# Order of chunks, first convolution taps, memory's lower parts and the parameters' transfer in the projection stage of a hybrid block

## The chip, the cores and the metric

The kernel runs on one Trainium2 chip, on all 8 cores at once, each with its own program instance and no exchange between cores. The metric is the device time in microseconds of the slowest core. TensorE (PE in the profile) multiplies, VectorE (DVE) and ScalarE (ACT) work elementwise, GpSimd (POOL) does little here, SyncE (SP) issues the transfers.

## The reference

One residual block over 1024 positions of width 1024, with a memory of 256 rows. Only what matters here:

```python
u = rmsnorm(h, norm_g)
b_a, c_a, xin_a, z_a, val_b, gate_b, z_b, q_x, z_x, g_a, g_b, g_x = split(u @ w_in)
ya = (silu(z_a) * b_a * causal_dwconv(c_a * xin_a, conv_a_w)) @ w_out_a        # 3 taps
yb = causal_dwconv(val_b * sigmoid(gate_b), conv_b_w) + conv_b_b               # 31 taps
yb = (silu(z_b) * silu(layernorm(yb))) @ w_out_b
k, v = split(rmsnorm(mem, mem_norm_g) @ w_kv)
yx = (silu(z_x) * softmax(q_x k^T / 16) v) @ w_out_x                           # 4 heads
h = h + (sigmoid(g_a) * ya + sigmoid(g_b) * yb + sigmoid(g_x) * yx) @ w_o
out = rmsnorm(h, final_g)
```

All of it is float32.

## The kernel before

**Tiling.** Each core owns 128 of the 1024 positions and a halo of 30 in front of them. Every core streams all the weights, as 72 chunks of 128 x 2048 values (1 MB each); CHUNK_ORDER is their order and CHUNK_AT gives a chunk's number. A chunk is named (kind, n, h): columns' half n, and half h of the inner dimension; for the paired kinds (gate, val, c_a, x_a) it is two blocks of 128 columns over the whole inner dimension, so that four pairs j = 0 to 3 make a kind. In the kernel before chunks 0 to 7 are gate and val in turns, 8 and 9 the first half tile of g_a, 10 and 11 that of k, 12 and 13 g_a's second, 14 and 15 k's second, 16 to 23 v and q in turns, 24 to 35 c_a, x_a and z_a in turns.

**Split products.** A float32 product is made from rounded parts. ScalarE rounds a chunk (L572, w_hi <- raw, in round_to), VectorE subtracts (L826, raw_low <- raw, w_hi, in split_to), and TensorE multiplies the upper part with both parts of the activations and the lower part with the upper one: for g_a 8 matmuls of 512 columns (L1139, L1140) and 4 (L1145); for pair chunks 16 of 316 columns (L1175) and 16 of 158 (L1183); for k 32 of 256 columns (L1208, L1209) and 16 (L1215, in key_tile). c_a and x_a are multiplied unsplit. The memory gets parts of its own: ScalarE makes mem_hi (L641, mem_round) and VectorE mem_lo (L896, mem_rest), eight blocks of each, in two groups of four during pairs j = 2 and 3. k and v need all of them.

**Transfers.** SyncE issues them all, in one queue: x, the halo, chunks 0 to 5, mem_columns, chunk 6, param (148 KB: taps, biases, gains of the layer norm), chunks 7 to 12, mem_rows, and the rest. Eight buffers hold chunks; a chunk is issued when the one eight before it is multiplied (chunk_done).

**glu.** For each pair j ScalarE copies the lower product of gate out (L650, gate_low), VectorE adds (L908), ScalarE takes the sigmoid (L660); the same for val (L658, L915), and VectorE multiplies them (L918, glu). Before each such step the engines first round or subtract some chunks ahead (pair_ready, tile_ready with `ahead`).

**The long convolution.** 31 taps on 8 channel blocks. The first 20 taps are products of ScalarE (160 of them: tap 0 writes conv_b itself with the bias, L552; taps 1 to 19 write tap_products, L558), which VectorE adds a whole tap at a time (L799, 19 adds, in add_products). The last 11 taps are VectorE's own (88 of them, L815, in taps); they wait for the eight of tap 0. How many of each are done behind each chunk's rounding or lower part is written out in a table, from chunk CONV_FROM on:

```python
CONV_FROM = CHUNK_AT["k", 0, 0]
PER_CHUNK = {"g_a": (4, 2), "k": (8, 6), "v": (9, 4), "q": (3, 1), "c_a": (8, 5), "x_a": (8, 5), "z_a": (3, 1)}
```

VectorE may add tap t only when products_by(chunk) says that ScalarE has made it.

**Behind glu.** ScalarE rounds up to chunk 10 (`round_to(CHUNK_AT["g_a", 0, 0] + 2)`) and then, with the first eight products behind chunk 10's rounding, goes on. VectorE makes lower parts up to chunk 9 before glu's last product, and up to `end_of("k", n) + 3` behind it, before k_lo (L843). TensorE:

```python
            pe.wait_ge(val_summed, PAIRS - 1)
            part("g_a", 0, 0)
            part("g_a", 0, 1)
            pe.wait_ge(gate_summed, PAIRS)
            pe.wait_ge(mem_lo_done, KB)
            key_tile(0)
            tile("g_a", 1)
            pe.wait_ge(val_summed, PAIRS)
            key_tile(1)
```

Of the kernel before, what the change touches and what calls it, by code (L numbers as in the profile page):

```python
# [15 lines left out]
P = 128  # L16
D = 1024
S = 1024
MEM = 256
KB = D // P  # L20
# [17 lines left out]
TILE_BLOCKS = COLS // P  # L38
CHUNK_KB = KB // 2
# [5 lines left out]
RAW_SLOTS = 8  # L45
SPLIT_SLOTS = 4
MEMORY_AT = 6
MEMORY_ROWS_AT = 13


# [11 lines left out]
def in_turns(*kinds):  # L62
    return [(kind, n, h) for n, h in HALVES for kind in kinds]


def one_tile(kind, n):
    return [(kind, n, h) for h in range(2)]


def tiles(*kinds):  # L70
# [3 lines left out]

CHUNK_ORDER = (in_turns("gate", "val") + one_tile("g_a", 0) + one_tile("k", 0) + one_tile("g_a", 1) + one_tile("k", 1)
               + in_turns("v", "q") + in_turns("c_a", "x_a", "z_a")
               + tiles("b_a", "z_b", "z_x") + in_turns("out_a", "g_x")
               + [("g_b", 0, 0), ("g_b", 0, 1), ("g_b", 1, 0), ("out_x", 0, 0), ("g_b", 1, 1), ("out_x", 0, 1),  # L80
# [36 lines left out]


ACT_TAPS = 20
CONV_FROM = CHUNK_AT["k", 0, 0]  # L120
PER_CHUNK = {"g_a": (4, 2), "k": (8, 6), "v": (9, 4), "q": (3, 1), "c_a": (8, 5), "x_a": (8, 5), "z_a": (3, 1)}
PER_CHUNK_LATER = (4, 2)


def conv_steps(c):

    kind, n, h = CHUNK_ORDER[c]
    steps = [PER_CHUNK[key] for key in ((kind, n, h), (kind, n), kind) if key in PER_CHUNK] + [PER_CHUNK_LATER]
    return steps[0] if c >= CONV_FROM else (0, 0)


def products_by(c):

    return sum(conv_steps(n)[0] for n in range(c + 1))

# [16 lines left out]
def build(nc, x_own, x_halo, mem, mem_channels, weights, params, final_g, out):  # L154
# [3 lines left out]
    with ctx:  # L158
# [323 lines left out]
        @block.sync  # L482
        def _(sp):
            def load(c):
                slot, before, _ = RAW_PLACES[c]
                if before is not None:
                    sp.wait_ge(chunk_done, before + 1)
                elif slot == RAW_SLOTS:

                    sp.wait_ge(b_turned, 2)  # L490
                elif slot > RAW_SLOTS:

                    sp.wait_ge(ln_squares_summed, 1)
                sp.dma_start(raw_chunk(c), weights[c]).then_inc(raw_loaded[slot], 16)

            sp.dma_start(x_gains[:], x_own).then_inc(own_loaded, 16)
            sp.dma_start(halo_rows[0:HALO, :], x_halo).then_inc(halo_loaded, 16)

            sp.dma_start(raw[:, 0, first_half], weights[0][:, first_half]).then_inc(first_half_loaded, 16)
            sp.dma_start(raw[:, 0, second_half], weights[0][:, second_half]).then_inc(raw_loaded[0], 16)  # L500
            for c in range(1, MEMORY_AT):
                load(c)
            sp.dma_start(mem_columns[:], mem_channels).then_inc(mem_channels_loaded, 16)
            load(MEMORY_AT)
            sp.dma_start(param[:], params).then_inc(param_loaded, 16)
            for c in range(MEMORY_AT + 1, MEMORY_ROWS_AT):
                load(c)
            for b in range(MB):
                sp.dma_start(mem_rows[:, b, :], mem[b * P:(b + 1) * P, :]).then_inc(mem_loaded[b], 16)
            for c in range(MEMORY_ROWS_AT, CHUNKS):  # L510
                load(c)

            sp.wait_ge(pv_done, 1)
            sp.dma_start(final_gain[:], final_g.to_broadcast([P, D])).then_inc(final_loaded, 16)
            for i, cols in enumerate(RIGHT_COLS):
                sp.wait_ge(out_ready[1], i + 1)
                sp.dma_start(out[:, cols], out_rows[:, cols]).then_inc(out_stored, 16)
            sp.wait_ge(out_stored, 2 * 16)
# [19 lines left out]
        def _(act):  # L538
# [23 lines left out]
            def round_to(c):  # L562

                while rounded[0] <= min(c, CHUNKS - 1):
                    n = rounded[0]
                    if n in SPLIT_AT:
                        m = SPLIT_AT[n]
                        wait_loaded(act, n)

                        if m >= SPLIT_SLOTS:  # L570
                            act.wait_ge(chunk_done, SPLIT_CHUNKS[m - SPLIT_SLOTS] + 1)
                        act.activation(w_hi[:, m % SPLIT_SLOTS, :], raw_chunk(n), ACT.Copy).then_inc(hi_done, 1)  # L572
                    rounded[0] += 1
                    multiply_taps(conv_steps(n)[0])

            def tile_ready(kind, n, ahead=3):
                round_to(end_of(kind, n) + ahead)
                act.wait_ge(chunk_done, end_of(kind, n) + 1)
# [66 lines left out]
            for j in range(PAIRS):  # L645
# [12 lines left out]
                act.activation(val[:], main[:, pair_banks("val", j), WIN:2 * WIN], ACT.Copy).then_inc(val_low_done, 1)  # L658
                act.wait_ge(gate_summed, j + 1)
                act.activation(gate[:], gate[:], ACT.Sigmoid).then_inc(gate_done, 1)  # L660
            round_to(CHUNK_AT["g_a", 0, 0] + 2)


            for n in range(2):
                tile_ready("g_a", n, 3 - n)
                act.activation(merged[:, half(n)], one_bank("g_a", n), ACT.Sigmoid).then_inc(g_a_done, 1)
                tile_ready("k", n)
                act.activation(in_two(k_hi, n), two_banks("k", n), ACT.Copy).then_inc(k_hi_done, 1)
                if n == 1:
                    mem_norm()  # L670
# [111 lines left out]
        def _(dve):  # L782
# [109 lines left out]
            def mem_rest(f):  # L892
                for i in range(2):
                    at = 2 * f + i
                    dve.wait_ge(mem_hi_done, 2 * f + 2)
                    dve.scalar_tensor_tensor(out=mem_lo[:, at, :], in0=mem_columns[:, at, :],  # L896
                                             scalar=gains[:, KB + at:KB + at + 1], in1=mem_hi[:, at, :].bitcast(F32),
                                             op0=ALU.mult, op1=ALU.subtract).then_inc(mem_lo_done, 1)


            for j in range(PAIRS):
                ahead = min(j + 1, 2)
                pair_ready("gate", j, ahead)
                dve.wait_ge(gate_low_done, j + 1)

                if j >= 1:
                    dve.wait_ge(glu_done, j)
                dve.tensor_tensor(gate[:], main[:, pair_banks("gate", j), 0:WIN], gate_low[:],  # L908
                                  ALU.add).then_inc(gate_summed, 1)
                if j >= 2:  # L910
                    mem_rest(2 * j - 4)
                    mem_rest(2 * j - 3)
                pair_ready("val", j, ahead)
                dve.wait_ge(val_low_done, j + 1)
                dve.tensor_tensor(val[:], main[:, pair_banks("val", j), 0:WIN], val[:], ALU.add).then_inc(val_summed, 1)  # L915
                dve.wait_ge(val_summed, j + 1)
                dve.wait_ge(gate_done, j + 1)
                dve.tensor_tensor(glu[:, PAIR * j:PAIR * j + PAIR, :], val[:], gate[:], ALU.mult).then_inc(glu_done, 1)  # L918
            split_to(CHUNK_AT["g_a", 0, 0] + 1)

            dve.wait_ge(glu_done, PAIRS)
            dve.wait_ge(param_loaded, 16)


            for n in range(2):
# [198 lines left out]
        def _(pe):  # L1124
# [70 lines left out]
                                         start=at == 0 and b == 0, stop=at == KB - 1 and b == PAIR - 1)  # L1195
                last.then_inc(chunk_done, 1)

            def key_tile(n):

                for h in range(2):  # L1200
                    c = CHUNK_AT["k", n, h]
                    blocks_of = [(k, b) for k in range(CHUNK_KB) for b in range(TILE_BLOCKS)]
                    pe.wait_ge(hi_done, SPLIT_AT[c] + 1)
                    for k, b in blocks_of:
                        at = h * CHUNK_KB + k
                        hi, _ = parts(c, k, slice(b * P, (b + 1) * P))
                        into = main[:, bank["k", n] + b // 2, b % 2 * MEM:(b % 2 + 1) * MEM]
                        pe.matmul(into, hi, mem_hi[:, at, :], start=at == 0 and b % 2 == 0, stop=False)  # L1208
                        pe.matmul(into, hi, mem_lo[:, at, :], start=False, stop=False)  # L1209
                    pe.wait_ge(lo_done, SPLIT_AT[c] + 1)  # L1210
                    for k, b in blocks_of:
                        at = h * CHUNK_KB + k
                        _, lo = parts(c, k, slice(b * P, (b + 1) * P))
                        into = main[:, bank["k", n] + b // 2, b % 2 * MEM:(b % 2 + 1) * MEM]
                        last = pe.matmul(into, lo, mem_hi[:, at, :], start=False, stop=at == KB - 1 and b % 2 == 1)  # L1215
                    last.then_inc(chunk_done, 1)

            def turn_rows(rows, n):

# [69 lines left out]
                pair_chunk("val", j)  # L1289


            pe.wait_ge(val_summed, PAIRS - 1)
            part("g_a", 0, 0)
            part("g_a", 0, 1)
            pe.wait_ge(gate_summed, PAIRS)
            pe.wait_ge(mem_lo_done, KB)
            key_tile(0)
            tile("g_a", 1)
            pe.wait_ge(val_summed, PAIRS)
            key_tile(1)  # L1300
            for n in range(2):
                if n == 0:
                    pe.wait_ge(g_a_done, 2)
# [195 lines left out]
```

## Time and profile before

| | |
|---|---|
| median of 3 runs | 278.68 us (277.86 to 279.06) |
| the profiled execution's own time | 278.43 us |
| its span, slowest core (core 2) | 276.4 us |
| spans of the eight cores | 274.5 to 276.4 us |
| TensorE busy | 264.4 us, 1558 matmuls |
| VectorE busy | 245.0 us, 291 instructions |
| ScalarE busy | 224.7 us, 351 instructions |
| transfers | 79.71 MB, mean 288 GB/s |

The span is from the first to the last instruction of one core; the time of a run has some 2 us more around it. Busy times are sums over the span of core 2. Matmuls overlap in the pipeline, so two following ones can each be listed longer than the distance between their starts; where a step is costed, the distance of starts is the better measure. A bracket behind a row of a timeline holds the idle time of the engine in front of it and what ended it.

### The profile page before, as it was taken

The page shows a single profiled execution, that of the slowest core. Times are in us where ns is not written, and L with a number is a line of the kernel's source. Part 1 is how long each engine was busy: PE and PEld are TensorE (multiplying, and loading weights), DVE is VectorE, ACT ScalarE, POOL GpSimd, SP SyncE. Part 2 cuts the span into 40 slices and gives each one's busy share as a digit, 9 for nine tenths or more (in the row PEclk, how much of TensorE's full clock was granted, in tenths as well). Part 3 has the DMA queues.
Part 4 walks back from the last instruction along what each step waited for, and adds up shares of the span by engine and source line. Part 5 has one row for each costly group of instructions (what it writes and reads, how often), then busy time and mean ns, then how long its engine had stood idle before and what let it go on. Part 6 is the DMA issues. An engine that isn't in the chain of part 4 may idle for free.

```text
span 276.4 us, 4137 instructions; the slowest of 8 cores (274.5 to 276.4 us)
## 1 busy us (share of the span) xinstructions
PE 264.4 (96%) x1558; PEld 231.6 (84%) x1558; DVE 245.0 (89%) x291; ACT 224.7 (81%) x351; POOL 12.5 (5%) x10
## 2 busy tenths in 40 slices
PE   8799998999999999999999999999999999999991
PEld 8699997798996887899999888888787888887881
DVE  3676749989999999999999999999898997999974
ACT  5779469699999999899979787779979978775362
POOL 1000000000000000000000000000000042054000
PEclk9889999999999999999999999999999999999998
DMA  6999999999998988999999999979999999999502
GB/s 145 341 312 341 327 340 339 326 339 332 334 334 273 277 229 252 224 263 324 267 320 307 302 338 315 340 219 273 318 326 335 340 337 330 347 338 337 116 0 76
DMA packets 11872, 79.71 MB, mean 288 GB/s; under 512 B 1327, under 2 KB 1839, under 8 KB 2637
## 3 DMA queue, kind: packets, MB, share of 16 engines
q1 hardware_dynamic: 11709, 79.26, 90.4%
q8 instruction: 12, 0.20, 0.3%
q10 hardware_dynamic: 144, 0.20, 0.2%
q14 instruction: 7, 0.06, 0.1%
HBM read 78.93 MB, written 0.52 MB: 287 GB/s over the span
## 4 chain that ended last, share of the span: by engine, by line
DVE 46%; PE 21%; issue 16%; ACT 12%; DMA 3%; DVEq 1%; SPq 0%; ACTq 0%
DVE raw_low L826 19%; DVE conv_b L799 8%; PE main L1175 6%; DVE conv_b L815 6%; ACT w_hi L572 5%; PE main L1183 5%; DMA raw<-weights 3%; PE main L1145 2%; PE main L1139 2%; PE main L1140 2%; DVE conv_a L948 1%; ACT tap_products L558 1%; ACT conv_b L725 1%; ACT conv_b L552 1%; DVE v_lo L934 1%
## 5 line engine op out<-in xcount | busy, mean ns | idle before, releaser
L826 DVE TENSOR_TENSOR raw_low<-raw,w_hi 128x2048 fp32r<-128x2048 f32 x57 | 130.7, 2314 | 7.4 <-ACT w_hi L572 7.2
L572 ACT ACTIVATE w_hi<-raw 128x2048 fp32r<-128x2048 f32 x57 | 107.8, 1911 | 15.2 <-PE main L1145 8.3
L1139 PE MATMUL main<-w_hi,u_parts 128*128 128x512 f32 x128 | 51.2, 400 | 0.0
L1140 PE MATMUL main<-w_hi,u_parts 128*128 128x512 f32 x128 | 50.3, 393 | 0.0
L558 ACT ACTIVATE tap_products<-glu,param 128x128 f32<-128x128 f32 x152 | 47.0, 395 | 3.3 <-DVE conv_b L799 3.2
L1145 PE MATMUL main<-raw_low,u_parts 128*128 128x512 f32 x120 | 32.9, 395 | 0.7 <-DVE raw_low L826 0.6
L1194 PEld LDWEIGHTS main<-u,raw 128*128 128x128 f32 x256 | 29.2, 191 | 0.4
L1194 PE MATMUL main<-u,raw 128*128 128x130 f32 x256 | 29.3, 275 | 0.0
L1139 PEld LDWEIGHTS main<-w_hi,u_parts 128*128 128x128 f32 x128 | 24.1, 188 | 5.1
L1140 PEld LDWEIGHTS main<-w_hi,u_parts 128*128 128x128 f32 x128 | 24.1, 188 | 5.0
L1145 PEld LDWEIGHTS main<-raw_low,u_parts 128*128 128x128 f32 x120 | 22.4, 188 | 6.5 <-DVE raw_low L826 1.5
L815 DVE SCALAR_TENSOR_TENSOR conv_b<-glu,param,conv_b 128x128 f32<-128x128 f32 x88 | 25.3, 347 | 2.8 <-ACT conv_b L552 0.9
L799 DVE TENSOR_TENSOR conv_b<-conv_b,tap_products 128x1024 f32<-128x1024 f32 x19 | 23.2, 1222 | 1.0
L1175 PE MATMUL main<-u_parts,w_hi 128*128 128x316 f32 x128 | 21.6, 321 | 1.8 <-DVE w_hi L872 1.4
L1175 PEld LDWEIGHTS main<-u_parts,w_hi 128*128 128x128 f32 x128 | 19.6, 197 | 2.3 <-DVE w_hi L872 1.6
L1183 PE MATMUL main<-u_parts,raw_low 128*128 128x158 f32 x128 | 15.7, 277 | 1.3 <-DVE raw_low L826 1.3
L1183 PEld LDWEIGHTS main<-u_parts,raw_low 128*128 128x128 f32 x128 | 15.6, 196 | 1.6 <-DVE raw_low L826 1.6
L529 POOL TENSOR_TENSOR y_b_lo<-conv_b,y_b_hi 128x512 fp32r<-128x512 f32 x2 | 5.2, 2626 | 223.2 <-ACT y_b_hi L749 223.2
L1208 PE MATMUL main<-mem_hi,w_hi 128*128 128x256 f32 x64 | 15.1, 279 | 0.0
L1209 PE MATMUL main<-mem_lo,w_hi 128*128 128x256 f32 x64 | 15.1, 279 | 0.0
L1139 PE MATMUL main<-w_hi,mem_hi 128*128 128x512 f32 x32 | 12.7, 398 | 0.0
L1140 PE MATMUL main<-w_hi,mem_lo 128*128 128x512 f32 x32 | 12.7, 396 | 0.0
(213 smaller groups left out, 397.6 us busy)
## 6 DMA issues: line engine op xcount, KB each, us to landing
raw<-weights SPq DMA_DIRECT2D x65, 1024.0 KB, 13.8
raw_after_a<-weights SPq DMA_DIRECT2D x3, 1024.0 KB, 16.6
raw_after_taps<-weights SPq DMA_DIRECT2D x3, 1024.0 KB, 17.9
raw<-weights SPq DMA_DIRECT2D x2, 512.0 KB, 8.7
mem_columns<-mem_channels SPq DMA_DIRECT2D x1, 1024.0 KB, 23.6
mem_rows<-mem SPq DMA_DIRECT2D x2, 512.0 KB, 21.8
x_gains<-x_own SPq DMA_DIRECT2D x1, 520.0 KB, 3.5
final_gain<-final_g SPq DMA_DIRECT2D x1, 512.0 KB, 19.1
```

The lines of the kernel that those rows point to most:

```text
L558: act.activation(tap_products[:, tap % 2, c, :], window, ACT.Copy, scale=weight).then_inc(tap_multiplied, 1)
L572: act.activation(w_hi[:, m % SPLIT_SLOTS, :], raw_chunk(n), ACT.Copy).then_inc(hi_done, 1)
L799: dve.tensor_tensor(conv_b[:], conv_b[:], tap_products[:, tap % 2, :, :], ALU.add).then_inc(tap_added, 1)
L815: dve.scalar_tensor_tensor(out=conv_b[:, c, :], in0=glu[:, c, tap:tap + TOK], scalar=param[:, at:at + 1], in1=conv_b[:, c, :], op0=ALU.mul ...
L826: dve.tensor_tensor(w_lo(n), raw_chunk(n), w_hi[:, m % SPLIT_SLOTS, :].bitcast(F32), ALU.subtract).then_inc(lo_done, 1)
L1139: pe.matmul(into, rows_hi[:, at, rows], hi, start=at == 0, stop=False)
L1140: pe.matmul(into, rows_lo[:, at, rows], hi, start=False, stop=False)
L1145: last = pe.matmul(into, rows_hi[:, at, rows], lo, start=False, stop=at == KB - 1)
L1175: pe.matmul(into, w_hi[:, slot, cols], u_parts[:, at, :], start=at == 0, stop=False)
L1183: last = pe.matmul(into, w_lo(c)[:, cols], u_hi[:, at, :], start=False, stop=at == KB - 1)
L1194: last = pe.matmul(into[:, b, :], raw_chunk(c)[:, cols], u[:, at, :], start=at == 0 and b == 0, stop=at == KB - 1 and b == PAIR - 1)
L1208: pe.matmul(into, hi, mem_hi[:, at, :], start=at == 0 and b % 2 == 0, stop=False)
```

## The change

Chunks 8 to 15 come as g_a, k, g_a, k and so on, half tile by half tile, and TensorE multiplies them in that order: k's first half directly behind g_a's first, each with its waits. The table of taps starts one chunk later in stream order (chunk 10, now g_a's second half), with the first 8 products and 5 own taps taken out of it and put directly behind glu on both engines. ScalarE does its 8 there before it rounds chunk 10, which it did ahead of them before. During pairs 2 and 3 VectorE makes the lower parts of chunks 7 and 9 in front of memory's lower parts, not behind them. The transfer of the parameters moves from behind chunk 6 to behind chunk 8. No instruction's work is changed.

```diff
+PARAMS_AT = 9
-CHUNK_ORDER = (in_turns("gate", "val") + one_tile("g_a", 0) + one_tile("k", 0) + one_tile("g_a", 1) + one_tile("k", 1)
+CHUNK_ORDER = (in_turns("gate", "val") + in_turns("g_a", "k")
                + in_turns("v", "q") + in_turns("c_a", "x_a", "z_a")
...
-CONV_FROM = CHUNK_AT["k", 0, 0]
-PER_CHUNK = {"g_a": (4, 2), "k": (8, 6), "v": (9, 4), "q": (3, 1), "c_a": (8, 5), "x_a": (8, 5), "z_a": (3, 1)}
+FIRST_STEPS = (8, 5)
+CONV_FROM = CHUNK_AT["g_a", 0, 1]
+PER_CHUNK = {"g_a": (4, 3), "k": (8, 5), "v": (8, 4), "q": (3, 1), "c_a": (8, 5), "x_a": (8, 5), "z_a": (3, 1)}
...
 def products_by(c):
-    return sum(conv_steps(n)[0] for n in range(c + 1))
+    return FIRST_STEPS[0] + sum(conv_steps(n)[0] for n in range(c + 1))
...
             sp.dma_start(mem_columns[:], mem_channels).then_inc(mem_channels_loaded, 16)
-            load(MEMORY_AT)
+            for c in range(MEMORY_AT, PARAMS_AT):
+                load(c)
             sp.dma_start(param[:], params).then_inc(param_loaded, 16)
-            for c in range(MEMORY_AT + 1, MEMORY_ROWS_AT):
+            for c in range(PARAMS_AT, MEMORY_ROWS_AT):
                 load(c)
...
-            round_to(CHUNK_AT["g_a", 0, 0] + 2)
+            multiply_taps(FIRST_STEPS[0])
             for n in range(2):
-                tile_ready("g_a", n, 3 - n)
+                tile_ready("g_a", n, 2)
...
                 if j >= 2:
+                    split_to(CHUNK_AT[("val", *HALVES[j])] + 2)
                     mem_rest(2 * j - 4)
                     mem_rest(2 * j - 3)
-                pair_ready("val", j, ahead)
+                pair_ready("val", j, min(ahead, 4 - j))
...
-            split_to(CHUNK_AT["g_a", 0, 0] + 1)
             dve.wait_ge(glu_done, PAIRS)
             dve.wait_ge(param_loaded, 16)
+            split_to(CHUNK_AT["k", 0, 0])
+            taps(FIRST_STEPS[1])
...
-            pe.wait_ge(val_summed, PAIRS - 1)
-            part("g_a", 0, 0)
-            part("g_a", 0, 1)
-            pe.wait_ge(gate_summed, PAIRS)
-            pe.wait_ge(mem_lo_done, KB)
-            key_tile(0)
-            tile("g_a", 1)
-            pe.wait_ge(val_summed, PAIRS)
-            key_tile(1)
+            for n in range(2):
+                pe.wait_ge(val_summed, PAIRS - 1 + n)
+                part("g_a", n, 0)
+                pe.wait_ge(gate_summed, PAIRS)
+                pe.wait_ge(mem_lo_done, KB)
+                key_part(n, 0)
+                part("g_a", n, 1)
+                key_part(n, 1)
```

key_part(n, h) is one turn of key_tile's loop over h, unchanged.

## Rows read from the trace of the kernel before

**Rows 1.** The profile's page, parts 1 (busy) and 4 (chain by engine).

```profile
PE 264.4 (96%) x1558; PEld 231.6 (84%) x1558; DVE 245.0 (89%) x291; ACT 224.7 (81%) x351; POOL 12.5 (5%) x10
...
DVE 46%; PE 21%; issue 16%; ACT 12%; DMA 3%; DVEq 1%; SPq 0%; ACTq 0%
```

**Rows 2.** A stretch of core 2: length, busy (instructions) by engine, clock, DMA share, GB/s.

```profile
53.70:82.00 28.30, 28.30 (x219) 27.18 (x218) 26.83 (x39) 28.30 (x59) 0.00 (x0) 1.00 1.00 335
```

**Rows 3.** Timeline of TensorE, core 2: start, us, engine, line, operation.

```profile
35.82 1.91 PE L1183 MATMUL main<-u_parts,raw_low 128*128 128x158 f32 x16
...
39.91 1.91 PE L1183 MATMUL main<-u_parts,raw_low 128*128 128x158 f32 x16
...
45.49 2.02 PE L1183 MATMUL main<-u_parts,raw_low 128*128 128x158 f32 x16 [1.32 <-DVE raw_low L826]
47.34 0.44 PE L1139 MATMUL main<-w_hi,u_parts 128*128 128x512 f32 x1
...
49.23 1.07 PE L1145 MATMUL main<-raw_low,u_parts 128*128 128x512 f32 x4
50.14 0.39 PE L1139 MATMUL main<-w_hi,u_parts 128*128 128x512 f32 x1
...
52.79 1.20 PE L1145 MATMUL main<-raw_low,u_parts 128*128 128x512 f32 x4 [0.64 <-DVE raw_low L826]
...
84.38 1.20 PE L1145 MATMUL main<-raw_low,mem_hi 128*128 128x512 f32 x4 [0.56 <-DVE raw_low L826]
```

**Rows 4.** Timeline of ScalarE, core 2: chunks 6 and 7, first products, chunk 11.

```profile
34.25 1.92 ACT L572 ACTIVATE w_hi<-raw 128x2048 fp32r<-128x2048 f32 x1 [3.73 <-DMA raw<-weights]
38.49 1.92 ACT L572 ACTIVATE w_hi<-raw 128x2048 fp32r<-128x2048 f32 x1 [2.32 <-DMA raw<-weights]
...
53.69 3.19 ACT L552 ACTIVATE conv_b<-glu,param 128x128 f32<-128x128 f32 x8 [2.43 <-DVE glu L918]
56.79 1.90 ACT L572 ACTIVATE w_hi<-raw 128x2048 fp32r<-128x2048 f32 x1
```

**Rows 5.** Timeline of VectorE, core 2.

```profile
40.81 0.49 DVE L908 TENSOR_TENSOR gate<-main,gate_low 128x316 f32<-128x316 f32 x1 [2.32 <-ACT gate_low L650]
41.55 1.68 DVE L896 SCALAR_TENSOR_TENSOR mem_lo<-mem_columns,x_gains,mem_hi 128x256 fp32r<-128x256 f32 x4 [0.25 <-ACT mem_hi L641]
43.15 2.28 DVE L826 TENSOR_TENSOR raw_low<-raw,w_hi 128x2048 fp32r<-128x2048 f32 x1
...
52.66 0.48 DVE L915 TENSOR_TENSOR val<-main,val 128x316 f32<-128x316 f32 x1
...
53.69 2.29 DVE L826 TENSOR_TENSOR raw_low<-raw,w_hi 128x2048 fp32r<-128x2048 f32 x1
...
82.04 2.28 DVE L826 TENSOR_TENSOR raw_low<-raw,w_hi 128x2048 fp32r<-128x2048 f32 x1
```

**Rows 6.** Spans by core: one of the seven others.

```profile
core 5: 275.4 us, clock 0.996
```

**Rows 7.** Timeline of ScalarE, core 5: chunk 7's rounding.

```profile
37.35 1.92 ACT L572 ACTIVATE w_hi<-raw 128x2048 fp32r<-128x2048 f32 x1 [1.94 <-DMA raw<-weights]
```

**Rows 8.** The page, part 6: transfers, KB each, median us from issue to landing.

```profile
raw<-weights SPq DMA_DIRECT2D x65, 1024.0 KB, 13.8
...
param<-params SPq DMA_DIRECT2D x1, 148.0 KB, 26.7
```

**Rows 9.** VectorE's groups by line, 53.7 to 82.0 us: busy, mean ns, idle before.

```profile
L826 DVE TENSOR_TENSOR raw_low<-raw,w_hi 128x2048 fp32r<-128x2048 f32 x6 | 13.7, 2289 | 0.2
L815 DVE SCALAR_TENSOR_TENSOR conv_b<-glu,param,conv_b 128x128 f32<-128x128 f32 x28 | 7.9, 347 | 1.3 <-ACT conv_b L552 0.9
L799 DVE TENSOR_TENSOR conv_b<-conv_b,tap_products 128x1024 f32<-128x1024 f32 x4 | 4.9, 1223 | 0.1
```

**Rows 10.** Stretch 12.0 to 15.5 us, cores 2 and 0; columns as in rows 2.

```profile
12.00:15.50 3.50, 3.25 (x14) 3.12 (x14) 2.65 (x4) 2.95 (x6) 0.00 (x0) 0.52 1.00 337
...
12.00:15.50 3.50, 3.43 (x24) 2.83 (x23) 2.75 (x4) 1.62 (x6) 0.00 (x0) 1.00 0.97 309
```

More of the change, by code:

```diff
@@ L1196, in whole_pair, with key_part @@
                 last.then_inc(chunk_done, 1)
[L1198 to L1216, printed above, removed]
+            def key_part(n, h):
+                c = CHUNK_AT["k", n, h]
+                blocks_of = [(k, b) for k in range(CHUNK_KB) for b in range(TILE_BLOCKS)]
+                pe.wait_ge(hi_done, SPLIT_AT[c] + 1)
+                for k, b in blocks_of:
+                    at = h * CHUNK_KB + k
+                    hi, _ = parts(c, k, slice(b * P, (b + 1) * P))
+                    into = main[:, bank["k", n] + b // 2, b % 2 * MEM:(b % 2 + 1) * MEM]
+                    pe.matmul(into, hi, mem_hi[:, at, :], start=at == 0 and b % 2 == 0, stop=False)
+                    pe.matmul(into, hi, mem_lo[:, at, :], start=False, stop=False)
+                pe.wait_ge(lo_done, SPLIT_AT[c] + 1)
+                for k, b in blocks_of:
+                    at = h * CHUNK_KB + k
+                    _, lo = parts(c, k, slice(b * P, (b + 1) * P))
+                    into = main[:, bank["k", n] + b // 2, b % 2 * MEM:(b % 2 + 1) * MEM]
+                    last = pe.matmul(into, lo, mem_hi[:, at, :], start=False, stop=at == KB - 1 and b % 2 == 1)
+                last.then_inc(chunk_done, 1)
             def turn_rows(rows, n):
```

## The prediction

> **What bounds the kernel now.** I read the page's busy times and its chain first: TensorE is busy 96% of the span, and yet the chain that ended last runs 46% over VectorE and 21% over TensorE [rows 1]. Matmuls are nearly gapless, but what releases them is mostly VectorE. Then the stretch behind the change: from 53.7 to 82.0 us TensorE and ScalarE are busy all the time and VectorE for 26.83 of 28.30 us [rows 2]. The three engines are level there, and none has slack to take up a delay.
>
> Next, where TensorE waits [rows 3]. Pair chunks follow each other at 4.09 us (35.82 to 39.91). Chunk 7's lower part would be due at 44.00 and starts at 45.49: 1.49 us lost. An upper part of g_a takes 1.89 (47.34 to 49.23), so chunk 9 wants its lower part at 50.14 + 1.89 = 52.03 and gets it at 52.79: 0.76 lost. Chunk 16 waits another 0.56 at 84.38.
>
> Why chunk 7 is late: ScalarE stands 2.32 us for its transfer and rounds it at 38.49 [rows 4]. Only behind that comes gate_low, so VectorE stands 2.32 us too, adds gate at 40.81, makes memory's four lower parts from 41.55, and only at 43.15 chunk 7's [rows 5]. The other cores hint that this chain carries through to the end: on core 5 the span is 275.4 against core 2's 276.4 [rows 6], and chunk 7 is rounded at 37.35 against 38.49 [rows 7].
>
> **The change, part by part.** Nothing is added or dropped: 160 products, 88 own taps, 19 adds, the same matmuls and transfers. Everything is a matter of order, and each engine takes its instructions in the order written.
>
> *Parameters behind chunk 8.* Chunks 7 and 8 no longer have 148 KB in front of them [rows 8]. By bytes that is 0.144 of a 1 MB chunk, whose 1.05 MB take 3.13 us at 335 GB/s [rows 2]: 0.45 us. The other bound: chunks 6 and 7 were both waited for, 4.24 us apart [rows 4], and 4.24 - 3.13 = 1.1. I take 0.9, nearer the measured pair, since 128 small pieces cost more than their bytes. The parameters themselves are wanted at 52 us only, so their own delay is free, and all that queues behind chunk 8 on SP keeps its place in the bytes.
>
> *Chunk 7's lower part in front of memory's.* VectorE's walk, with steps from rows 5 (memory's four 1.6, 41.55 to 43.15, their 1.68 less an overlap of 0.08 with the next; so a lower part 2.2 by its 2.28 and gate 0.4 by its 0.49; val and glu 1.03, 52.66 to 53.69): gate at 40.81 - 0.9 = 39.9; chunk 7's lower part 40.3 to 42.5; memory's to 44.1; val, glu to 45.1; chunk 8 to 47.3; gate to 47.7; chunk 9, now k's, to 49.9; memory's last four to 51.5; val and glu to 52.5. So the 1.49 at chunk 7 is gone: its lower part starts at 44.00, and TensorE is done with chunk 8 at 44.00 + 3.74 + 0.91 = 48.65 (45.49 to 49.23, and to 50.14).
>
> *k's first half in second place.* It waits for all eight of memory's lower parts, at 51.5, 2.85 us after TensorE is free. Before, g_a's second half lay between, and memory's were done at 50.45 (52.66 less a lower part). **This is the new wait**, and behind it on TensorE queue all later chunks. 2.2 us of it are chunk 9's lower part, which now stands in front of memory's on VectorE.
>
> *The first taps.* Before, ScalarE rounded chunk 10 ahead of glu; while it did eight products (53.69 to 56.79) VectorE made chunk 10's lower part, and then stood for 0.9 [rows 4, 5, 9]. Now the products come first: 52.5 to 55.6, then the rounding of chunk 10 to 57.5. VectorE has only its five taps meanwhile, and these need all eight products: it is empty from 52.5 to 55.7, works 1.4, and starts chunk 10's lower part at 57.5, where it was 53.69.
>
> *What that is worth.* VectorE from chunk 10's lower part to chunk 16's: 53.69 to 82.04, 28.35 us [rows 5]; in it 6 lower parts, 4 adds, one k_lo and 28 taps, with 1.3 us idle in front of taps [rows 9]. The new order has 6, 4, one and 24. Off come the 0.9 idle, 0.2 in front of chunk 11 (its rounding, begun at 56.79, ended at 58.7), and four taps at 0.26 (six take 1.6): 26.2. Chunk 16's lower part starts at 57.5 + 26.2 = 83.7 against 82.04: **+1.6**. TensorE waited for exactly this one before (0.56), so it takes the shift over. The first half of v, the next work with VectorE nearly always busy, has the same taps and adds as before, and of TensorE's 12.0 us without work in the whole span [rows 1] little is left behind it to give back.
>
> TensorE's own sum says nearly the same: it waits 2.85 for memory, 0.3 for chunk 10's rounding (k's first half is done at 51.5 + 5.6 = 57.1; 5.6 is 48 matmuls where g_a's 2.8 is 12, from the four by four of both), 0.45 for its lower part: 3.6 against 1.49 + 0.76, +1.35. The Trainium skill (Trainium Kernel Development and Optimization, Performance Expectations) calls matmul busy time a bad metric and points to weight loads. Those are busy 27.18 of 28.30 us [rows 2]; by that rule TensorE is the bound of this stretch, and the sum would be +1.35 and not +1.6.
>
> *What is covered.* Chunk 17's transfer is issued when chunk 9 is done, some 3 us later than before (57.1, k's half being the longer). The DMA engines are full there (share 1.00) [rows 2], so it stands behind earlier chunks either way, and from 57.1 to its rounding near 83 it has 26 us where a chunk takes 13.8 from issue to landing [rows 8]: I cost it at nothing. What loses this cover is a landing more than 10 us late. By chunk 23 both orders have made 88 products, and 49 taps against 48, so conv_a and the layer norm see nothing.
>
> The sum: span 276.4 + 1.6 = 278.0, this execution's own time 278.43 + 1.6 = 280.0. The median of the runs shown is 0.25 above it: **280.3 us**. With the parameters at 0.45 or 1.1 it is 280.75 or 280.1. (A measurement of this kernel can tell about 0.5%, 1.4 us.)
>
> **Rivals.** *The clock falls in the new wait.* Core 2's granted clock averages 0.52 from 12.0 to 15.5 us, its lower level, right behind a wait of TensorE; core 0 keeps 1.00 at the same place [rows 10]. A wait of 2.85 us could do the same. Half speed for 3.5 us makes k's first half 1.75 later, of which 0.75 is taken up by the two waits at chunk 10, and VectorE's 83.7 hides most of the rest: at most 1.0, 281.3 us. The Trainium skill (TensorE: Matmul & The Clock Gate, Part 1) has 1.2 GHz as the idle state and 2.4 as the busy one; by that rule the slowest of eight cores would likely be one that fell. Against it: the waits at 45 and 52 us, if shorter, are followed by 1.00 [rows 2].
>
> *VectorE starts earlier.* The 2.32 us in front of gate could go whole, not 0.9 of them, if chunk 7 loses its lag behind chunk 6. Everything is then 1.4 earlier: +0.2, 278.9 us, no change. For it: landings here are uneven, 37.35 on core 5 [rows 7]. Against it: by the 3.13 us of its own bytes chunk 7 can't follow 34.25 before 37.4, which is 1.1 earlier, unless chunk 6 comes earlier too.
>
> *Alternating pays.* g_a's halves cost TensorE 2.8 us and k's 5.6, for the same rounding and lower part; in turns they even out the demand, so the waits at chunks 9 and 16 vanish beside that at 7: 0.76 + 0.56 + 1.49 = 2.8 us. This decides from the point where memory's lower parts come less than 1.3 us after TensorE is free: then -1.5, 277.2 us, faster. Against it are the 2.2 us of chunk 9's lower part in front of them, and VectorE's 3.2 us with nothing to do.
>
> **How the numbers follow.** Forecast 0.45; the clock's rival 0.15; VectorE earlier, or slack that I don't see, 0.28; alternating pays 0.12. Of the first two, with bounds 279.6 to 281.8, five sixths lie above 280.07: slower 0.50, and what is left of them goes to no change, 0.38; faster 0.12. The range 278.4 to 281.7 leaves out the faster case and the last of the clock's.
>
> **What would show it.** TensorE idle 2 to 3.5 us in front of k's first half, released by mem_lo; no wait at chunk 7's lower part; VectorE idle some 3 us in front of its first taps; chunk 10's lower part near 57.5 and chunk 16's near 83.7. I am wrong if the wait in front of k is under 1.3 us, or if chunk 16's lower part starts by 82 though chunk 10's is late.

## The result and the profile after

The changed kernel takes 280.83 us (median of 20 runs), the kernel before 278.61 (20 runs): **ratio 1.0068, interval 1.0056 to 1.0081**, some 1.9 us slower. (In five of the changed kernel's 20 runs, at 295 us and more, one die ran at a lower clock; such runs, of any kernel, are left out of the ratios, and the median of the other 15 is 280.39.) The prediction was 280.3 us, slower by 0.6%.

The profiled execution took 280.9 us, its slowest core, now core 3, 278.9. The span of each core and its mean granted clock:

```profile
core 0: 277.4 us, clock 0.983
core 1: 277.2 us, clock 0.989
core 2: 277.9 us, clock 0.984
core 3: 278.9 us, clock 0.983
core 4: 277.4 us, clock 0.981
core 5: 277.7 us, clock 0.988
core 6: 276.3 us, clock 0.994
core 7: 277.9 us, clock 0.987
```

The cores do not start this stage at the same moment, so I compare on each core **the distance from the start of chunk 7's rounding to the first matmul of c_a** (chunk 24), called the chain below. Distances to a lower part are to its start, too. In the kernel before it is 116.83 - 38.49 = 78.34 on core 2, and 78.3 to 78.5 on all eight; after the change it is 80.9 to 81.5. Behind c_a nothing moved: from there to the first matmul of out_a (the first of ya's output product) it is 75.27 in both.

The page of after, its busy times and slices of the clock and of two engines:

```profile
PE 266.6 (96%) x1558; PEld 233.9 (84%) x1558; DVE 244.8 (88%) x291; ACT 225.0 (81%) x351; POOL 12.5 (4%) x10
...
DVE  2677659589999999999999999999889896999974
ACT  4878569499999999799998886789979978676352
...
PEclk9999999689999999999999999999999999999998
```

VectorE has done the same work in a longer span, and the clock shows a dip in the eighth slice that the kernel before has not.

TensorE of after, core 3, timeline (compare [rows 3]; code lines are 3 or 4 further down):

```profile
39.23 1.91 PE L1187 MATMUL main<-u_parts,raw_low 128*128 128x158 f32 x16
40.98 2.54 PE L1179 MATMUL main<-u_parts,w_hi 128*128 128x316 f32 x16
43.36 1.91 PE L1187 MATMUL main<-u_parts,raw_low 128*128 128x158 f32 x16
47.84 1.18 PE L1149 MATMUL main<-raw_low,u_parts 128*128 128x512 f32 x4 [0.60 <-DVE raw_low L829]
52.06 0.55 PE L1211 MATMUL main<-mem_hi,w_hi 128*128 128x256 f32 x1 [3.04 <-issue]
58.54 1.68 PE L1218 MATMUL main<-mem_hi,raw_low 128*128 128x256 f32 x13
```

Chunk 7's lower part (43.36) follows chunk 6's at 4.13 us, without a wait: the first gain is there. Instead TensorE stands 3.04 us in front of k's first half. The profile puts the release down to "issue", which means that it shows nothing that was waited for, but VectorE's rows below say what it was: memory's last four lower parts end at 51.96. And k's first half, 5.6 us before the change, runs from 52.06 to 60.41.

VectorE of after, core 3 (compare [rows 5]):

```profile
40.39 0.49 DVE L911 TENSOR_TENSOR gate<-main,gate_low 128x316 f32<-128x316 f32 x1 [2.37 <-ACT gate_low L653]
40.79 2.28 DVE L829 TENSOR_TENSOR raw_low<-raw,w_hi 128x2048 fp32r<-128x2048 f32 x1
42.99 1.67 DVE L899 SCALAR_TENSOR_TENSOR mem_lo<-mem_columns,x_gains,mem_hi 128x256 fp32r<-128x256 f32 x4
...
48.09 2.28 DVE L829 TENSOR_TENSOR raw_low<-raw,w_hi 128x2048 fp32r<-128x2048 f32 x1
50.29 1.67 DVE L899 SCALAR_TENSOR_TENSOR mem_lo<-mem_columns,x_gains,mem_hi 128x256 fp32r<-128x256 f32 x4
51.88 0.48 DVE L919 TENSOR_TENSOR val<-main,val 128x316 f32<-128x316 f32 x1
52.39 0.49 DVE L922 TENSOR_TENSOR glu<-val,gate 128x316 f32<-128x316 f32 x1
56.23 1.40 DVE L818 SCALAR_TENSOR_TENSOR conv_b<-glu,param,conv_b 128x128 f32<-128x128 f32 x5 [3.35 <-ACT conv_b L555]
57.93 2.29 DVE L829 TENSOR_TENSOR raw_low<-raw,w_hi 128x2048 fp32r<-128x2048 f32 x1 [0.30 <-ACT w_hi L575]
...
83.90 2.28 DVE L829 TENSOR_TENSOR raw_low<-raw,w_hi 128x2048 fp32r<-128x2048 f32 x1
```

Gate comes at 40.39, 2.3 us behind chunk 7's rounding (40.81 - 38.49 before): the landing is earlier on the mean of the cores, the lag behind it is the same. Between glu and the first taps VectorE has nothing for 3.35 us, and 0.30 more for chunk 10's rounding. ScalarE is the other side of it, empty from glu's sigmoid to glu itself, then with the products in front of the rounding. It stood 2.43 us there before [rows 4] and stands 4.04 now, since chunk 10's rounding, which used to fill 1.9 us of that wait, comes behind the products:

```profile
38.07 1.91 ACT L575 ACTIVATE w_hi<-raw 128x2048 fp32r<-128x2048 f32 x1 [2.37 <-DMA raw<-weights]
...
52.91 3.19 ACT L555 ACTIVATE conv_b<-glu,param 128x128 f32<-128x128 f32 x8 [4.04 <-DVE glu L922]
56.01 1.89 ACT L575 ACTIVATE w_hi<-raw 128x2048 fp32r<-128x2048 f32 x1
```

Counted from chunk 7's rounding, chunk 16's lower part stood at 82.04 - 38.49 = 43.55 before and stands at 83.90 - 38.07 = 45.83 now: +2.3 on VectorE. That is its idle time: from gate's sum (40.81 before, 40.39 now) to chunk 16's lower part it was empty for 1.84 us before and is empty for 4.14 now. ScalarE, busy all the time in this stretch before [rows 2], is not what chunk 16 waits for: its rounding ends 3.1 us ahead of the lower part before, and 3.2 us after the change. To the first matmul of c_a it is +2.6 on core 1 (80.95) and +3.1 on core 3 (81.43), where it ends with this row of TensorE:

```profile
119.50 2.73 PE L1198 MATMUL main<-u,raw 128*128 128x130 f32 x23
```

The two cores differ in the stretch from 49 to 58 us; core 1 and then core 3, columns as in rows 2:

```profile
49.00:58.00 9.00, 8.02 (x58) 7.13 (x57) 5.30 (x12) 6.59 (x14) 0.00 (x0) 1.00 0.98 340
...
49.00:58.00 9.00, 5.96 (x29) 5.97 (x29) 5.31 (x13) 5.09 (x10) 0.00 (x0) 0.62 1.00 339
```

The numbers behind the length are the busy times (and instructions) of TensorE, its weight loads, VectorE, ScalarE and GpSimd, then the clock, the DMA share and GB/s. Core 1 keeps the full clock; core 3 (as cores 0 and 2) has 0.62 as its mean, cores 4, 6 and 7 have 0.81, core 5 has 1.00. The chain is 81.2 to 81.5 on the three with 0.62 and 80.91 to 80.95 on the other five.

### The profile page after: what moved, and what is told of

The parts are those of the page before. It is cut to its first block, busy times and chain, and to the rows that moved or that the text cites. A ratio compares the mean times of both kernels' runs of the same rounds, so it can differ in the third digit from the quotient of the medians.

```text
span 278.9 us, 4138 instructions; the slowest of 8 cores (276.3 to 278.9 us)
## 1 busy us (share of the span) xinstructions
PE 266.6 (96%) x1558; PEld 233.9 (84%) x1558; DVE 244.8 (88%) x291; ACT 225.0 (81%) x351; POOL 12.5 (4%) x10
## 4 chain that ended last, share of the span: by engine, by line
PE 58%; DMA 15%; DVE 11%; ACT 6%; issue 6%; SPq 3%; DVEq 0%; ACTq 0%
DMA raw<-weights 15%; PE main L1149 12%; PE main L1143 11%; PE main L1144 11%; PE main L1198 10%; DVE raw_low L829 6%; PE main L1211 3%; PE main L1212 3%; PE main L1218 3%; ACT w_hi L575 3%; SPq L496 2%; PE turn L1225 1%; ACT conv_b L728 1%; DVE raw_low_after_taps L829 1%; DVE raw_low_after_a L829 1%
## 5 line engine op out<-in xcount | busy, mean ns | idle before, releaser
L1179 PE MATMUL main<-u_parts,w_hi 128*128 128x316 f32 x128 | 20.4, 311 | 1.2 <-DVE w_hi L875 1.1
L1211 PE MATMUL main<-mem_hi,w_hi 128*128 128x256 f32 x64 | 17.7, 311 | 3.0 <-issue 3.0
L1179 PEld LDWEIGHTS main<-u_parts,w_hi 128*128 128x128 f32 x128 | 18.6, 188 | 1.6 <-DVE w_hi L875 1.2
L1212 PE MATMUL main<-mem_lo,w_hi 128*128 128x256 f32 x64 | 17.5, 307 | 0.0
L1211 PEld LDWEIGHTS main<-mem_hi,w_hi 128*128 128x128 f32 x64 | 14.0, 218 | 3.6 <-issue 3.4
L1212 PEld LDWEIGHTS main<-mem_lo,w_hi 128*128 128x128 f32 x64 | 14.0, 218 | 0.1
```

The source lines that it names most:

```text
L1179: pe.matmul(into, w_hi[:, slot, cols], u_parts[:, at, :], start=at == 0, stop=False)
```

## The experiments

Eleven kernels ran, each in five rounds against the kernel before on the same chip. "Chain" is the distance defined above, the middle of the eight cores and in brackets the largest; "chunk 16's lower part" is its distance from chunk 7's rounding; "6 to 7" is the distance between the roundings of chunks 6 and 7, mean of the eight.

| kernel | ratio to before (interval) | 6 to 7 | chunk 16's lower part | chain (largest) |
|---|---|---|---|---|
| before | 1 | 4.11 | 43.56 | 78.35 (78.48) |
| after | 1.0068 (1.0056 to 1.0081) | 3.50 | 45.85 | 80.94 (81.49) |
| params_alone | 0.9978 (0.9964 to 0.9992) | 3.25 | 43.56 | 78.34 (78.61) |
| low7_alone | 0.9991 (0.9977 to 1.0005) | 4.03 | 43.20 | 78.00 (78.53) |
| round10_first | 1.0048 (1.0024 to 1.0073) | 3.12 | 42.95 | 78.98 (81.53) |
| memory_first | 1.0065 (1.0045 to 1.0085) | 3.51 | 45.85 | 80.94 (81.49) |
| round10_level | 1.0031 (1.0002 to 1.0059) | 3.20 | 42.95 | 78.88 (80.35) |
| both_level | 0.9981 (0.9967 to 0.9994) | 3.51 | 42.95 | 78.27 (79.52) |
| clock_filled | 1.0050 (1.0032 to 1.0068) | 3.20 | 45.86 | 80.95 (81.00) |
| params_and_low7 | 0.9954 (0.9938 to 0.9970) | 3.41 | 43.20 | 78.02 (79.09) |
| turns_alone | 1.0002 (0.9988 to 1.0015) | 4.87 | 43.55 | 78.35 (78.45) |
| turns_params_low7 | 0.9963 (0.9948 to 0.9978) | 3.34 | 43.21 | 78.05 (78.37) |
| after_params_back | 1.0089 (1.0069 to 1.0110) | 3.66 | 45.86 | 80.94 (81.01) |

**params_alone**, from the kernel before:

```diff
-            load(MEMORY_AT)
+            for c in range(MEMORY_AT, PARAMS_AT):
+                load(c)
             sp.dma_start(param[:], params).then_inc(param_loaded, 16)
-            for c in range(MEMORY_AT + 1, MEMORY_ROWS_AT):
+            for c in range(PARAMS_AT, MEMORY_ROWS_AT):
```

> The kernel before with the parameters' transfer behind chunk 8 and nothing else. I look at two distances on each core: from chunk 6's rounding to chunk 7's (before: 3.44 to 4.81 us, mean 4.1) and from chunk 7's rounding to the first matmul of c_a (78.3 to 78.5 before, 80.9 to 81.5 after the change). Theory (VectorE's chain hangs on chunk 7's landing): the first distance falls by 0.5 to 0.9, the second stays at 78.4, the time falls by as much, ratio 0.997 to 0.998. Rival (parameters are too small to matter, landings scatter anyway): both unchanged, ratio 1.000.

Chunk 7 follows chunk 6 by 3.25 us and not 4.11, the chain is unchanged, and the ratio of 0.9978 is 0.6 us. The 0.9 us that I took for this were the right size for the landing; the time keeps 0.6 of them, by its interval 0.2 to 1.0.

**low7_alone**, from the kernel before:

```diff
+                if j == 2:
+                    split_to(CHUNK_AT[("val", *HALVES[j])] + 2)
                 if j >= 2:
                     mem_rest(2 * j - 4)
```

> The kernel before with chunk 7's lower part in front of memory's first four on VectorE, nothing else. Theory (VectorE is the bound): TensorE's wait at chunk 7's lower part (1.49 us) goes, but VectorE gains only the 0.25 us in front of memory's parts; from chunk 7's rounding to c_a's first matmul 78.1 (before 78.35), ratio 0.999. Rival (TensorE is the bound): 76.9, ratio 0.995.

The chain is 78.00, 0.35 less: VectorE's theory within 0.1 us, and far from 76.9. TensorE's wait at chunk 7 was removed and paid almost nothing: what it gained it waits for again at chunk 9's lower part, as on core 1:

```profile
50.85 1.20 PE L1147 MATMUL main<-raw_low,u_parts 128*128 128x512 f32 x4 [0.53 <-DVE raw_low L826]
```

The time alone (0.9991) could not have told it from no change.

**turns_alone**, from the kernel before, with key_part and TensorE's loop of the changed kernel:

```diff
-... one_tile("g_a", 0) + one_tile("k", 0) + one_tile("g_a", 1) + one_tile("k", 1)
+... in_turns("g_a", "k")
-CONV_FROM = CHUNK_AT["k", 0, 0]
+CONV_FROM = CHUNK_AT["g_a", 0, 1]
-PER_CHUNK = {"g_a": (4, 2), ...
+PER_CHUNK = {("g_a", 0, 1): (8, 6), "g_a": (4, 2), ...
-                tile_ready("g_a", n, 3 - n)
+                tile_ready("g_a", n, 2)
```

> The kernel before with the order of chunks alone changed: g_a and k in turns, TensorE's waits as in the changed kernel; chunk 10 is still rounded, and its lower part made, ahead of the first products and taps, and the counts of steps per place in the stream are those of before. Theory (VectorE is the bound and its sum is the same, only TensorE's waits change place): chunk 16's lower part 43.56 behind chunk 7's rounding as before, c_a's first matmul 78.4, ratio 0.999 to 1.001; the wait in front of k is under 1 us. Rival from the prediction (alternating evens out the demand and pays): 77.5 or less, ratio 0.997. Rival (k in second place costs of itself): 79.5 or more, ratio 1.004.

Chain 78.35, ratio 1.0002. Turns cost nothing and bring nothing here, so the rival "alternating pays" is out in this form.

**round10_first**, from the changed kernel:

```diff
-PER_CHUNK = {"g_a": (4, 3), ...
+PER_CHUNK = {("g_a", 0, 1): (0, 0), "g_a": (4, 3), ...
+            round_to(CHUNK_AT["g_a", 0, 1])
             multiply_taps(FIRST_STEPS[0])
...
-            split_to(CHUNK_AT["k", 0, 0])
+            split_to(CHUNK_AT["g_a", 0, 1])
             taps(FIRST_STEPS[1])
```

> The changed kernel, but chunk 10 is rounded ahead of the first eight products, and its lower part made ahead of the first five taps, as before the change; its share of (4, 3) steps is taken out of it and made up later. Theory (the 3.3 us in which VectorE is empty in front of its first taps is what costs): VectorE reaches chunk 11's lower part 3 us sooner, chunk 16's lower part stands 42.9 behind chunk 7's rounding (after the change 45.85), TensorE becomes the bound, c_a's first matmul is 78.6 behind chunk 7's rounding (after the change 80.9), ratio to the kernel before 0.998 to 1.001. Rival (the wait for memory's parts in front of k costs): still 80.9 or more, ratio 1.006.

VectorE, core 1, timeline:

```profile
51.26 2.29 DVE L830 TENSOR_TENSOR raw_low<-raw,w_hi 128x2048 fp32r<-128x2048 f32 x1
54.49 1.40 DVE L819 SCALAR_TENSOR_TENSOR conv_b<-glu,param,conv_b 128x128 f32<-128x128 f32 x5 [0.94 <-ACT conv_b L555]
56.30 2.29 DVE L830 TENSOR_TENSOR raw_low<-raw,w_hi 128x2048 fp32r<-128x2048 f32 x1 [0.41 <-ACT w_hi L575]
```

The 3.35 us without work are 0.94 again, chunk 16's lower part stands at 42.95 (42.9 expected), and six cores have a chain of 78.8 to 79.3. Of the 2.9 us at chunk 16, 2.3 are VectorE's idle time, back at 1.84 us; the other 0.6 are the three own taps that this kernel leaves out in front of chunk 16. The chain gains 2.15 us (80.93 to 78.78). The ratio missed, at 1.0048, for two reasons that the profile names. From c_a to out_a it takes 76.4 us on six cores, where the kernel before and the changed one take 75.27: the steps left out of chunk 10 are paid for there. And cores 4 and 7 have chains of 81.53 and 80.36: their clock fell in TensorE's wait. Core 4, in three stretches:

```profile
48.00:50.70 2.70, 0.90 (x4) 0.38 (x3) 2.70 (x3) 2.70 (x7) 0.00 (x0) 1.00 0.98 337
50.70:57.50 6.80, 5.17 (x24) 5.21 (x25) 5.80 (x12) 5.55 (x10) 0.00 (x0) 0.50 0.97 336
57.50:62.00 4.50, 4.50 (x33) 4.19 (x32) 4.01 (x5) 4.50 (x10) 0.00 (x0) 1.00 1.01 337
```

A stretch with 0.90 us of work in 2.70, then 6.8 us at 0.50. The chains of these two cores are 1.6 and 2.8 us longer than 78.77, where TensorE is the bound, against at most 0.6 in the changed kernel.

**round10_level**, from round10_first:

```diff
-PER_CHUNK = {("g_a", 0, 1): (0, 0), ... "q": (3, 1), ...
+PER_CHUNK = {("g_a", 0, 1): (0, 0), ... "q": (4, 2), ...
```

> As round10_first, with the steps taken out of chunk 10 made up before c_a begins: q's four chunks have (4, 2) instead of (3, 1). In round10_first the distance from chunk 7's rounding to c_a's first matmul was 78.8 as forecast, but from there to the first matmul of out_a it was 76.4 where all other kernels have 75.3. Theory (four products and taps too few by chunk 23 were paid for in the stage of c_a): 78.8 to 79.2 and 75.3, ratio to the kernel before 0.998 to 1.001. Rival (something else in the later stage costs 1.1 us): 76.4 stays, ratio 1.004.

From c_a to out_a it is 75.27 again: the 1.1 us were the missing steps. With the steps made up by chunk 23, the chain is still 2.1 us shorter than the changed kernel's on the cores that keep their clock. And TensorE is the bound there: on core 1 the chain of work that ended last runs over TensorE's lines alone from chunk 7 to c_a. Three cores (0, 3, 7) have 80.1 to 80.35 by the clock, the other five 78.8 to 78.9, which goes with a ratio of 1.0031 (from four executions), above what was expected: I had left the clock out of that forecast.

**memory_first**, from the changed kernel:

```diff
-                if j >= 2:
+                if j == 2:
                     split_to(CHUNK_AT[("val", *HALVES[j])] + 2)
+                if j >= 2:
                     mem_rest(2 * j - 4)
...
-                pair_ready("val", j, min(ahead, 4 - j))
+                pair_ready("val", j, ahead)
```

> The changed kernel, but memory's last four lower parts stand in front of chunk 9's lower part on VectorE, as before the change. Theory (VectorE is the bound up to chunk 16): the wait in front of k falls from 2.9 us to 0.7, but VectorE's sum is the same, and c_a's first matmul stays 80.9 behind chunk 7's rounding; what falls is only the clock's part (0.3 to 0.5 us on cores that had lost it for 6.8 us), ratio to the kernel before 1.005 to 1.007. Rival (TensorE's wait is the cost): 78.7, ratio 0.998 to 1.000.

The middle of the chains, and chunk 16's lower part, are as in the changed kernel to 0.01 us. TensorE's wait in front of k has only moved on, to the rounding of chunk 10; core 0:

```profile
56.12 0.50 PE L1144 MATMUL main<-w_hi,u_parts 128*128 128x512 f32 x1 [2.26 <-ACT w_hi L575]
```

So the order of memory's parts costs nothing while VectorE is the bound. Core 2's 81.49 is VectorE's too: its chunk 16 stands at 46.41, after a wait of ScalarE for chunk 9's landing.

**both_level**: round10_level with memory_first's edit.

> round10_level with memory's last four lower parts in front of chunk 9's lower part. memory_first showed that this alone is worth nothing while VectorE is the bound. Theory (with chunk 10 rounded first TensorE is the bound in the stretch, so the 2.2 us of the wait in front of k now count): chunk 7's rounding to c_a's first matmul 77.4 to 78.0, out_a 75.3 behind it, ratio to the kernel before 0.995 to 0.997. Rival (the two don't add up): 78.8, ratio 0.999.

0.5 us better in the chain than round10_level (78.27 against 78.8), not the 0.8 to 1.4 expected, and 75.8 behind c_a, so that by out_a next to nothing is left of it; the ratio missed too, at 0.9981 against 0.995 to 0.997. That the rest is again VectorE's, whose chunk 16 stands at 42.95 as in round10_level, with more taps in q's chunks behind it, is argued and not shown. What the ratio gains over round10_level's 1.0031 goes with the clock, which fell on three cores there and on none here behind 40 us. (Core 0, with 79.52, had it at 0.50 from 11.0 to 17.8 us, and its TensorE has no gap behind chunk 7's rounding.)

**clock_filled**, from the changed kernel:

```diff
                 pe.wait_ge(gate_summed, PAIRS)
+                if n == 0:
+                    for _ in range(16):
+                        pe.matmul(turn[:, 0, 0:2 * WIN], u_hi[:, 0, own], u_parts[:, 0, :], start=True, stop=True)
                 pe.wait_ge(mem_lo_done, KB)
```

> The changed kernel with 16 matmuls of 316 columns (2.35 us) into an unused bank while TensorE waits in front of k's first half; their results are read by nobody. Theory (the wait makes the granted clock fall on most cores, at a cost of 0.3 to 0.6 us where it lasts 6.8 us and nothing where 3.4, since VectorE is the bound): no core's clock falls between 45 and 60 us, all cores have 80.9 from chunk 7's rounding to c_a's first matmul, ratio to the kernel before 1.005 to 1.007. Rival (the clock is what costs): ratio 1.000 to 1.002.

Core 0's row for 49 to 58 us, the others have 1.00 too:

```profile
49.00:58.00 9.00, 8.27 (x64) 7.76 (x63) 5.30 (x13) 5.52 (x12) 0.00 (x0) 1.00 1.00 347
```

All eight chains are 80.93 to 81.00. So work in the wait keeps the clock here, and the clock's part of the changed kernel's loss is the 0.3 to 0.55 us that three of eight cores had over 80.93, and not the loss. In the time this is 1.0050 against 1.0068, with intervals that overlap; the time alone does not settle it.

**params_and_low7**: params_alone and low7_alone together.

> The kernel before with two parts of the change only: parameters behind chunk 8, chunk 7's lower part in front of memory's first four. Theory (both gains stand on VectorE's chain and add): chunk 7 rounded 3.3 us behind chunk 6 on the mean, c_a's first matmul 78.0 behind chunk 7's rounding, ratio 0.996 to 0.998.

**turns_params_low7**: the same on turns_alone.

> turns_alone with the parameters behind chunk 8 and chunk 7's lower part in front of memory's first four: all of the change but the first taps in front of chunk 10 and chunk 9's lower part in front of memory's last four. Theory: as params_and_low7, 78.0 from chunk 7's rounding to c_a's first matmul, ratio 0.995 to 0.997. If the turns are what costs: 79 or more.

Both have the 78.0 expected, and **params_and_low7, at 277.40 us and a ratio of 0.9954, is faster than both kernels of this case**; in 0.9963 the turns are not told apart from it. Its largest chains, 79.09 and 78.65, are on two cores whose ScalarE waited 1.6 and 1.3 us for the landing of chunk 9.

Two kernels of this table, turns_params_low7 and memory_first, differ in the first taps alone: their place and the table of steps, which gives VectorE one own tap more by chunk 16 in memory_first. Turns, parameters, chunk 7's lower part and memory's parts are the same. VectorE on core 5, first turns_params_low7, then memory_first:

```profile
56.60 1.67 DVE L817 SCALAR_TENSOR_TENSOR conv_b<-glu,param,conv_b 128x128 f32<-128x128 f32 x6 [0.94 <-ACT conv_b L554]
...
53.94 1.40 DVE L818 SCALAR_TENSOR_TENSOR conv_b<-glu,param,conv_b 128x128 f32<-128x128 f32 x5 [3.36 <-ACT conv_b L555]
```

Chunk 16's lower part moves from 43.21 to 45.85, of which 2.56 are idle time of VectorE, the chain from 78.05 to 80.94, and the ratio from 0.9963 to 1.0065. **The first taps' place costs 2.9 us of chain by itself**, more than the whole change loses.

**after_params_back**: the changed kernel with PARAMS_AT = 7.

> The changed kernel with the parameters' transfer back behind chunk 6. Theory: chunk 7's rounding 4.1 us behind chunk 6's on the mean over cores (3.5 in the changed kernel's profile), 80.9 to 81.5 from there to c_a's first matmul as in the changed kernel, ratio to the kernel before 1.008 to 1.010 (the changed kernel: 1.0068).

The ratio is 1.0089 against 1.0068, which is the 0.6 us of params_alone, but the two intervals overlap and this one rests on four executions. Its distance from 6 to 7, 3.66, is shorter than the 4.1 expected; that distance scatters from one execution to the next (4.03, 4.11 and 4.87 in the other three kernels with the old place, 3.12 to 3.51 in the nine with the new one). The clock fell on four cores here, each for 3.4 us, and all eight chains are 80.9 to 81.0.

## Why the prediction was right, and where it was not

- *What bounds the stage: VectorE's chain from chunk 7's landing.* Right. TensorE's sum by itself would have given low7_alone 1.5 us and memory_first 2.2; they gave 0.35 and 0. In that sum chunk 10's rounding stands at 0.3 where the prediction's own times, 57.5 and 57.1, give 0.4; nothing hangs on it. The Trainium skill (Trainium Kernel Development and Optimization, Performance Expectations) takes the busy share of weight loads as a measure of how close a kernel is to its roofline, and the prediction named TensorE as the bound of the stretch by it. Weight loads were busy 27.18 of 28.30 us there before [rows 2], and yet taking TensorE's waits away moved the chain by 0.35 us and 0: the measurement decides. TensorE is next in line: with 2.3 us of idle time and three taps off VectorE (round10_first, round10_level) it was the bound.
- *Parameters, -0.9.* Measured -0.6 (0.2 to 1.0) in the time, -0.9 in params_alone's landings (4.11 to 3.25).
- *The new wait in front of k, 2.85 us.* There, with 3.04 on core 3; it is 2.1 to 3.0 on seven cores and 0.90 on core 1, where TensorE came late. It cost nothing by itself (memory_first).
- *First taps: VectorE empty for 3.2 us, chunk 10's lower part 3.8 later.* 3.35 measured; counted from chunk 7's rounding, 57.5 - 37.6 = 19.9 forecast and 57.93 - 38.07 = 19.86 measured. This is the step that costs: it is what round10_first gives back, and between turns_params_low7 and memory_first it is all that differs.
- *Chunk 16's lower part.* From chunk 7's rounding 83.7 - 37.6 = 46.1 forecast, 45.85 measured, 0.25 less.
- *Behind chunk 16 the first half of v "has the same taps and adds as before", so the shift stays.* Missed by 0.3 us: from chunk 16's to chunk 21's lower part it took 23.04 before and 107.24 - 83.90 = 23.34 after. 0.20 us of it is a wait of VectorE for chunk 19's rounding, which it did not have before. That this 0.3 and the 0.25 of the line above cancel is luck.
- *VectorE starts earlier still (the case of no change).* It did not: the distance from 6 to 7 fell by 0.6 on the mean, not by 2.3.
- *Alternating pays (the case of faster).* turns_alone: no.
- *The clock as a rival with 0.15, at most 1.0 us.* It was no rival but came with the forecast: six of eight cores lost the clock in or right behind the wait. Its place and the reason why VectorE hides most of it were right; as a separate case it was under-weighted, and the cost is up to 0.55 us on the slowest cores. The Trainium skill (TensorE: Matmul & The Clock Gate, Part 1) has 1.2 GHz as the idle state; the trace agrees with the level, at 0.50 of the full clock on six of eight cores.
- *"The waits at 45 and 52 us, if shorter, are followed by 1.00".* As an argument against a fall it was weak: 1.3 us of waiting are not 3.

The sum: +2.6 in the chain, -0.6 for the parameters, up to 0.5 for the clock on the slowest cores, is 2.0 to 2.5; 1.9 measured (1.6 to 2.3 by the interval), 1.6 forecast. By the parts of the change: the first taps' place +2.9, chunk 7's lower part -0.35, the parameters -0.6, the turns and memory's order nothing.

## What to carry to other kernels

Where three engines are level, a wait that is removed from one of them may pay only what the one in front of it gets back: sum the idle time of the engine that releases, not of the one that waits. Work put directly behind its input (the first taps behind glu) was a loss of 2.9 us here, since both engines had other work to fill its latency. Chunk 10's rounding and lower part, independent of glu, filled it before the change. And measure such a change from a landmark inside the kernel, core by core: on most cores the chain agreed to 0.05 us where the time of a run scattered by 1, and the few cores that lay 0.2 to 2.8 higher could be looked at one by one.

## What the runs showed of the hardware

A single wait of TensorE of 2.1 to 3.4 us between 46 and 60 us went with a fall of the granted clock to 0.50, for 3.4 or 6.8 us, on some cores and not on others: on six of eight in after (waits 2.1 to 3.0), two in round10_first, three in round10_level, three in memory_first and four in after_params_back, while a wait of 2.40 in after, three of 2.2 to 2.3 in memory_first and one of 3.02 in after_params_back left it at 1.00. One core of turns_alone fell at 1.55 us. With 16 matmuls in the wait whose results nobody reads, which left TensorE idle for at most 0.65 us there, it stayed at 1.00 on all eight.

The same fall cost nothing to 0.55 us where VectorE was the bound (after) and 1.3 to 2.8 us where TensorE was (round10_first, round10_level).

And 148 KB in small pieces in front of a 1 MB chunk held that chunk back by 0.8 us: 4.17 us between the two roundings is the mean of the four kernels with the old place (3.66 to 4.87), 3.34 of the nine with the new one (3.12 to 3.51). Their bytes alone are 0.45 us, by the prediction's estimate.
